# First eight expert indices from an 8x8 grid of sums, and the first query's weights in a ring slot of their own turn

## The chip, the core and the metric

The kernel runs on one core of one Trainium2 chip. The metric is the device time of one execution in microseconds; lower is better. The core's engines are named as in the profile: PE (TensorE; PEld is its weight load), DVE (VectorE), ACT (ScalarE), POOL (GpSimd) and SP (SyncE, which here only issues DMAs). Sixteen DMA engines move data between HBM and the on-chip memory; the profile lists their traffic by queue: q1 holds what SP issues, q0 what POOL issues.

## What is computed

One inference step of a two-layer decoder for 256 prompt tokens and 64 sample tokens (320 in all, D = 1024). Each layer has a mixer (gated linear attention beside a gated delta rule), a channel mixer called PEER, and a gated embedding. The change lies in PEER. Cut to that, the reference is:

```
q  = (x @ w_pq).reshape(T, 8, 2, 128)                 # 8 heads, two halves of a query
s  = einsum('thcd,hcnd->thcn', q, keys)               # 128 scores per half
sv, si = top_k(s, 16)                                 # 16 best of each half
cand     = sv[:, :, 0, :, None] + sv[:, :, 1, None, :]          # 16 x 16 sums
cand_idx = si[:, :, 0, :, None] * 128 + si[:, :, 1, None, :]
cv, ci = top_k(cand.reshape(T, 8, 256), 16)           # 16 best sums
idx  = take_along_axis(cand_idx.reshape(T, 8, 256), ci)
gate = softmax(cv)
u, v = u_tab[idx], v_tab[idx]                         # 16384 experts, rows of 1024 f32
out  = einsum('thk,thkd->td', gate * gelu(einsum('td,thkd->thk', x, u)), v)
```

With both lists in falling order, the sum of places i and j (from 0) has at least (i+1)(j+1)-1 sums that are no smaller, so the eight best sums have places below 8 in both lists.

## The kernel before

**Stages.** A layer runs through the mixer (some 260 us), then the output projection, then PEER's gathers and the gated embedding beside them (to about 1150 us in layer 0), then a short end. The tokens stand in three tiles: two of 128 prompt tokens and one of 64 sample tokens. The output projection has twelve units, (tile, block of 256 columns), in the order OUT_UNITS: the four of tile 0 first (units 0 to 3), then those of tiles 1 and 2 by turns (units 4 to 11). PE makes a unit, DVE adds it to the residual (line 1862), and unit n waits for the addition of unit n-2 less one (mix_add, line 2453).

**The early start of PEER.** PEER works in 20 steps, one per head and 128 tokens (8 heads for tile 0, 8 for tile 1, 4 for the sample tile, which carries two heads at a time). Step 0, head 0 of tile 0, starts before the projection is done: after unit 3, PE makes head 0's query for tile 0 (first_query, line 2427), ACT copies it and the scores (first_scores, line 1093), and DVE runs first_search and first_search_rest (lines 1427 and 1441) ahead of the additions of units 4 and up. first_search finds the sixteen best of each half, forms the 256 sums, takes the eight best and turns them into eight rows' indices (first_index(0)); first_search_rest takes the other eight and the gates. Each index list is passed to POOL by idx_ready. The other heads' queries are made after the projection, head 1 first (HEADS).

**The gathers.** POOL fetches, for each of the 16 rows of a step, one row of peer_u and one of peer_v per token: an indirect DMA of 128 x 4 KB (lines 793 and 802), in groups of four (a quad): four u, four v, and so on, 640 in all per layer. Eight slots of each kind exist; a u gather waits until DVE has used the slot (u_free), a v gather until PE has (v_free). Quads 0 and 1 need the first eight indices, quads 2 and 3 the second eight, quad 4 those of step 1. DVE multiplies u rows with x (dots), ACT applies gelu, DVE the gate (weigh), ACT makes a diagonal matrix of it, and PE adds the v rows (quad). PE's first quad stands between output units 9 and 10, its second behind the first full query and its scores.

**The weight ring.** Five slots of 1 MB (wring, RING = 5) take the 31 weight blocks of a layer in turn: 0 to 13 for the mixer, 14 to 17 for the output (B_OUT = 14), 18 to 26 for the queries (B_PQ = 18; 18 is head 0 for the first query, 19 to 26 are heads 1 to 7 and 0), 27 to 30 for the embedding. SP issues the loads in this order (load_block, line 554), each behind a wait until the block that held the slot has been used. Between 18 and 19 it issues the 2 MB store of the sample states (line 582). Block n goes to slot n % 5, so block 19 takes the slot of block 14, which is free when the last unit of its columns, unit 5, is made; the last block goes to slot 1.

```
elif n >= B_PQ + RING:
    sp.wait_ge(q_mm, 1 + 2 * (n - RING - B_PQ))
elif n >= B_OUT + RING:
    sp.wait_ge(mix_mm, OUT_UNITS.index((2, n - RING - B_OUT)) + 1)
```

q_mm counts queries made (1 is the first query), mix_mm the output units made. PE waits for a block in arrived (line 2007).

Of the kernel before, what the change touches and what calls it, by code (L numbers as in the profile page):

```python
# [36 lines left out]
RING = 5  # L37
# [4 lines left out]
def hybrid_trunk(nc, x_prompt, x_sample, state_gla, state_gdn, state_conv, p_prompt, p_sample,  # L42
# [38 lines left out]
    B_PLE = B_PQ + HP + 1  # L81

    def ring_slot(n):
        return 1 if n == len(blocks) - 1 else n % RING

    ctx = ExitStack()
    with ctx:
# [431 lines left out]
        def _(sp):  # L519
# [33 lines left out]

            def load_block(layer, n):
                t, c = blocks[n]
                if n == len(blocks) - 1:
                    sp.wait_ge(q_mm, 1 + 2 * HP)
                elif n >= B_PQ + RING:
                    sp.wait_ge(q_mm, 1 + 2 * (n - RING - B_PQ))
                elif n >= B_OUT + RING:  # L560
                    sp.wait_ge(mix_mm, OUT_UNITS.index((2, n - RING - B_OUT)) + 1)
                elif n >= RING:
                    sp.wait_ge(unit_mm, LAST_OF_BLOCK[n - RING] + 1)
                sp.dma_start(wring[:, ring_slot(n), :, :],
                             t[bass.ds(layer, 1), :, c:c + WCOLS].rearrange(
                                 "o (k p) n -> p (o k) n", p=P)).then_inc(w_loaded[ring_slot(n)], 16)
# [701 lines left out]
        def _(dve):  # L1268
# [129 lines left out]

            def first_index(half, picks):

                k = slice(8 * half, 8 * half + 8)
                picks.after(dve.tensor_scalar(cij[:, 0, k], ci[:, k], 4, None,
                                              ALU.logical_shift_right))
                picks.after(dve.tensor_scalar(cij[:, 1, k], ci[:, k], 15, None, ALU.bitwise_and))
                picks.settle()
                picks.after(dve.tensor_copy(cijf[:, :, k], cij[:, :, k]))
                picks.settle()
                for c in range(2):
                    picks.after(dve.tensor_tensor(
                        onehot[:, c, k, :], iota16[:, :].unsqueeze(1).to_broadcast([P, 8, TOPK]),  # L1410
                        cijf[:, c, k].unsqueeze(2).to_broadcast([P, 8, TOPK]), ALU.is_equal))
                picks.settle()
                for c in range(2):
                    picks.after(dve.tensor_tensor(
                        onehot[:, c, k, :], onehot[:, c, k, :],
                        topf[:, c, :].unsqueeze(1).to_broadcast([P, 8, TOPK]), ALU.mult))
                picks.settle()
                for c in range(2):
                    picks.after(dve.tensor_reduce(pick[:, c, k], onehot[:, c, k, :], AX, ALU.add))
                picks.settle()  # L1420
                picks.after(dve.scalar_tensor_tensor(idx_f[:, k], pick[:, 0, k], float(NK),
                                                     pick[:, 1, k], ALU.mult, ALU.add))
                picks.settle()
                dve.tensor_scalar(idx_u[:, 0, k], idx_f[:, k], table_base[:, 0:1], None,
                                  ALU.add).then_inc(idx_ready, 1)

            def first_search(picks):

                for part in range(2):
                    pick_part(0, part, False, picks)  # L1430
                    pick_part(0, part, True, picks)
                picks.settle()
                cf = cand[:, :, :].rearrange("p a b -> p (a b)")
                picks.after(dve.max(cv[:, 0:8], cf))
                picks.after(dve.tensor_copy(topf[:, :, :], topi[:, :, :]))
                picks.settle()
                picks.after(dve.max_index(ci[:, 0:8], cv[:, 0:8], cf))
                picks.settle()
                first_index(0, picks)

            def first_search_rest(picks):
                cf = cand[:, :, :].rearrange("p a b -> p (a b)")
# [542 lines left out]
        def _(pe):  # L1985
# [48 lines left out]
            for layer in range(DEPTH):  # L2034
# [460 lines left out]
                def query(hd, c, part):  # L2495

                    blk, t0 = B_PQ + 1 + POS[hd], P if hd == 0 else 0
                    if part == 0 and c == 0:
                        arrived(blk)
                    if part == 0 and POS[hd] > 0:  # L2500
                        pe.wait_ge(q_out, 1 + 2 * (POS[hd] - 1) + c + 1)
                    for k in range(4 * part, 4 * part + 4):
                        ins = mm(ps[:, 6 + c, t0:NT], wring[:, blk % RING, k, P * c:P * (c + 1)],
                                 aT[:, k, t0:NT], k == 0, k == KD - 1)
                    if part == 1:
                        ins.then_inc(q_mm, 1)
# [155 lines left out]
```

## Time and profile before

| what | value |
|---|---|
| time, median of 3 runs | 2340.55 us (2339.88 to 2340.76) |
| the profiled execution | 2345.14 us, span 2343.3 us |
| busy: PE, DVE, POOL, ACT | 1688.9, 1446.7, 1308.3, 685.1 us |
| chain that ended last, by engine | DMA 33%, PE 32%, POOL 16%, DVE 9%, issue 7%, ACT 3% |
| gathers (u and v) | 640 and 640, median 16.2 and 16.1 us from issue to landing |
| DMA traffic | 763.21 MB, mean 326 GB/s |
| loads of query weights | 18, 1 MB each, median 19.8 us to landing |

The span runs from the first to the last instruction. The DMA share of a stretch is the mean busy share of the sixteen engines; it can read a little over 1 where packets overlap. A DMA's issue on POOL or SP is not its transfer: the issue is an instruction of that engine, the packets follow.

### The profile page before, as it was taken

To read this page: it belongs to the slowest core of one execution; us is meant where nothing else is said; L and a number is where in the kernel's file an instruction comes from. 1 tells how busy PE (TensorE), PEld (TensorE's weight loads), DVE (VectorE), ACT (ScalarE), POOL (GpSimd) and SP (SyncE) were. 2 spreads that over 40 slices of the span, in tenths; PEclk is the share of its full clock that TensorE was granted. 3 is DMA by queue.
4 is the path that set the end of the run, shared out by engine and by line. 5 is a ranking of instruction groups with operands and counts; after the bars stand their busy time and mean duration, and the time that the engine had idled before them with its cause. 6 is when DMAs were issued, how large, how long until landed. Compare 5 with 4: busy or idle time off the path is not lost.

```text
span 2343.3 us, 26540 instructions
## 1 busy us (share of the span) xinstructions
PE 1688.9 (72%) x9170; PEld 895.1 (38%) x9170; DVE 1446.7 (62%) x3684; ACT 685.1 (29%) x1649; POOL 1308.3 (56%) x1393
## 2 busy tenths in 40 slices
PE   7999997775656645566799999967664566565586
PEld 5777763222112211112367687533221122111133
DVE  2555566666676776676526455656666676776665
ACT  3324332222222322222332333422221332322223
POOL 2013257667777777767400232566677777776772
PEclk9999998887678877778999999988877788767788
DMA  8321299999999999999863205999999999999995
GB/s 241 110 79 38 83 394 399 406 406 406 409 409 409 409 409 409 409 400 409 312 207 108 80 16 176 393 403 405 406 406 409 409 409 409 409 409 409 404 409 205
DMA packets 268444, 763.21 MB, mean 326 GB/s; under 512 B 27002, under 2 KB 99634, under 8 KB 268312
## 3 DMA queue, kind: packets, MB, share of 16 engines
q0 software_dynamic: 187424, 682.78, 73.8%
q1 hardware_dynamic: 80888, 78.74, 10.6%
q8 instruction: 75, 1.23, 0.2%
q14 instruction: 57, 0.47, 0.1%
HBM read 752.70 MB, written 8.72 MB: 325 GB/s over the span
## 4 chain that ended last, share of the span: by engine, by line
DMA 33%; PE 32%; POOL 16%; DVE 9%; issue 7%; ACT 3%; DVEq 0%; SPq 0%; POOLq 0%; ACTq 0%
DMA arena<-in_peer_u_dram,idx_u 32%; PE ps L1987 31%; POOL arena L793 9%; POOL arena L802 7%; DVE arena L1486 4%; ACT arena L1140 1%; DVE arena L1373 0%; DVE arena L1679 0%; DMA arena<-in_peer_v_dram,idx_u 0%; DVE wgt L1494 0%; DMA out_dram<-arena 0%; DVE arena L1682 0%; DVE top L1337 0%; DVE xn L1883 0%; ACT L878 0%
## 5 line engine op out<-in xcount | busy, mean ns | idle before, releaser
L1987 PE MATMUL ps<-arena 64*64 64x512 f32 (+6 forms) x5856 | 965.4, 675 | 600.8 <-ACT arena L1140 587.7
L1486 DVE CUSTOM_DVE_ANT_0 arena<-arena,ps 128x1024 f32<-128x1024 f32 x640 | 779.5, 1221 | 520.0 <-DMA arena<-in_peer_u_dram,idx_u 499.9
L1987 PEld LDWEIGHTS ps<-arena 64*64 64x64 f32 (+5 forms) x5856 | 373.1, 174 | 1132.1 <-issue 958.0
L802 POOL DMA_INDIRECT arena<-in_peer_v_dram,idx_u x640 | 604.5, 945 | 298.7 <-PE ps L1987 157.8
L793 POOL DMA_INDIRECT arena<-in_peer_u_dram,idx_u x640 | 608.4, 951 | 247.4 <-issue 179.3
L1987 PE MATMUL ps<-aT,wring 128*128 128x320 f32 (+1 forms) x1280 | 366.5, 442 | 2.4 <-ACT aT L1115 2.4
L1132 ACT ACTIVATE gelu<-hid 128x4 f32<-128x4 f32 x160 | 32.9, 206 | 1088.3 <-DVE hid L1486 1088.3
L1987 PEld LDWEIGHTS ps<-aT,wring 128*128 128x128 f32 x1280 | 243.4, 196 | 147.0 <-issue 58.0
L1987 PE MATMUL ps<-wring,aT 128*128 128x256 f32 (+1 forms) x1024 | 208.9, 388 | 3.3 <-ACT aT L1206 1.7
L1140 ACT ACTIVATE arena<-ident,wgt 128x128 f32<-128x128 f32 x512 | 163.5, 390 | 72.6 <-DVE wgt L1494 72.6
L1987 PEld LDWEIGHTS ps<-wring,aT 128*128 128x128 f32 (+1 forms) x1024 | 162.5, 178 | 56.3 <-issue 31.7
L693 POOL TENSOR_TENSOR arena<-xn,seqmask 64x1024 f32<-64x1024 f32 x8 | 15.6, 1945 | 235.4 <-PE ps L2120 235.0
L1132 ACT ACT_TABLE_LOAD x58 | 74.4, 1283 | 1.0
L1486 DVE DVE_READ_ACCUMULATOR2_ANT hid<- 128x1 f32 x640 | 52.6, 82 | 0.0
L1090 ACT ACT_TABLE_LOAD x40 | 51.3, 1283 | 0.7
L1679 DVE SCALAR_TENSOR_TENSOR arena<-arena,par 128x255 f32<-128x255 f32 (+2 forms) x72 | 41.3, 573 | 2.6
L1140 ACT ACTIVATE arena<-twin,wgt 128x64 f32<-128x64 f32 x128 | 34.1, 336 | 15.3 <-DVE wgt L1494 15.3
L1494 DVE TENSOR_TENSOR wgt<-gelu,gate 128x4 f32<-128x4 f32 x160 | 26.1, 163 | 9.7 <-ACT gelu L1132 4.9
L922 ACT ACTIVATE arena<-ps 128x256 f32<-128x256 f32 x24 | 9.1, 381 | 75.0 <-PE ps L1987 75.0
L1987 PE MATMUL ps<-reset,ident 128*128 128x320 f32 x66 | 21.8, 488 | 12.6 <-POOLq L673 12.6
L1718 DVE SCALAR_TENSOR_TENSOR arena<-arena,ps 64x128 f32<-64x128 f32 x24 | 8.3, 346 | 32.0 <-PE ps L1987 31.7
L1044 ACT ACTIVATE arena<-ps 128x512 f32<-128x512 f32 (+1 forms) x26 | 15.1, 580 | 43.1 <-PE ps L1987 43.1
(351 smaller groups left out, 1357.6 us busy)
## 6 DMA issues: line engine op xcount, KB each, us to landing
wring<-in_w_in_dram SPq DMA_DIRECT2D x28, 1024.0 KB, 5.8
wring<-in_w_peer_q_dram SPq DMA_DIRECT2D x18, 1024.0 KB, 19.8
arena<-in_peer_u_dram,idx_u POOLq DMA_INDIRECT x640, 16.2
arena<-in_peer_v_dram,idx_u POOLq DMA_INDIRECT x640, 16.1
wring<-in_w_out_dram SPq DMA_DIRECT2D x8, 1024.0 KB, 5.0
wring<-in_w_ple_gate_dram SPq DMA_DIRECT2D x8, 1024.0 KB, 16.7
arena<-in_state_gdn_dram POOLq DMA_DIRECT2D x2, 2048.0 KB, 18.8
out_dram<-arena SPq DMA_DIRECT2D x2, 2048.0 KB, 9.3
```

The source lines that it names most:

```text
L693: ins = pool.tensor_tensor(vmask[rows, r, :, :], v1[rows, 2, hd * P:(hd + 1) * P].unsqueeze(1).to_broadcast([64, NB, P]), seqmask[rows, :] ...
L793: pool.indirect_dma_start(urow[:, n % G, :], None, u_l, bass.IndirectOffsetOnAxis(ap=at, axis=0)).then_inc(u_loaded[n % G], 16)
L802: pool.indirect_dma_start(vrow[:, n % G, :], None, v_l, bass.IndirectOffsetOnAxis(ap=at, axis=0)).then_inc(v_loaded[n % G], 16)
L922: act.activation(raw[:, f, 0:SEQ], ps[:, b, 0:SEQ], ACT.Copy)
L1044: act.activation(slot(to[i], R)[:, :, 0:R], heads(i + 3 * (k % 2), R, R), ACT.Copy).then_inc(solve_act, 1)
L1090: act.activation(gexp[:, :], cv[:, :], ACT.Exp, bias=ncv[:, 0:1], accum_out=esum[:, 0:1]).then_inc(gate_exp, 1)
L1132: act.activation(gelu[:, step % 3, c], hid[:, step % 3, c], ACT.Gelu).then_inc(gelu_ready, 1)
L1140: act.activation(diag[:, n % G, 0:cols], unit[:, 0:cols], ACT.Copy, scale=wgt[:, step % 3, n % TOPK:n % TOPK + 1]).then_inc(diag_ready, 1)
L1486: dve.tensor_tensor_reduce(out=urow[:, n % G, :], in0=urow[:, n % G, :], in1=x_bank, scale=1.0, scalar=0.0, op0=ALU.mult, op1=ALU.add, acc ...
L1494: dve.tensor_tensor(wgt[:, step % 3, k:k + Q4], gelu[:, step % 3, k:k + Q4], gate[:, step % 3, k:k + Q4], ALU.mult).then_inc(wgt_ready, 1)
L1679: own.after(dve.scalar_tensor_tensor(out_p[:, d:], raw[:, f, 0:SEQ - d], w, out_p[:, d:], ALU.mult, ALU.add))
L1987: return pe.matmul(out, lhsT, rhs, start=start, stop=stop, skip_group_check=True)
```

## The change

It has two parts. **The search:** first_search now takes the eight best of each half, forms their 64 sums, and makes the first eight indices from those, with grids of 8 where 16 stood; its three pairs of instructions over the two lists become one each. What the other eight indices need (the cut of the scores, the second maxima, all 256 sums, the second copy of the list) has moved to first_search_rest. **The ring:** block 19 goes to slot 3, which block 18 leaves when the first query is made, and every later block goes one slot lower; SP's waits follow, and PE counts how often a slot has been loaded.

```diff
     def ring_slot(n):
-        return 1 if n == len(blocks) - 1 else n % RING
+        return n % RING if n <= B_PQ else (n - 1) % RING
+
+    def times_loaded(n):
+        return sum(ring_slot(m) == ring_slot(n) for m in range(n + 1))
...
                 t, c = blocks[n]
-                if n == len(blocks) - 1:
-                    sp.wait_ge(q_mm, 1 + 2 * HP)
-                elif n >= B_PQ + RING:
+                if n > B_PQ + RING:
                     sp.wait_ge(q_mm, 1 + 2 * (n - RING - B_PQ))
-                elif n >= B_OUT + RING:
-                    sp.wait_ge(mix_mm, OUT_UNITS.index((2, n - RING - B_OUT)) + 1)
+                elif n > B_PQ + 1:
+                    sp.wait_ge(mix_mm, OUT_UNITS.index((2, n - B_PQ - 2)) + 1)
+                elif n == B_PQ + 1:
+                    sp.wait_ge(q_mm, 1)
...
             def first_search(picks):
-                for part in range(2):
-                    pick_part(0, part, False, picks)
-                    pick_part(0, part, True, picks)
+                pick_first(0, picks)
+                few = cand2[:, 0:64]
+                picks.after(dve.tensor_tensor(
+                    few.rearrange("p (a b) -> p a b", b=8),
+                    top[:, 0, 0:8].unsqueeze(2).to_broadcast([P, 8, 8]),
+                    top[:, 1, 0:8].unsqueeze(1).to_broadcast([P, 8, 8]), ALU.add))
+                for c in range(2):
+                    picks.after(dve.max_index(topi[:, c, 0:8], top[:, c, 0:8],
+                                              scores[:, 0, c, :]))
                 picks.settle()
-                cf = cand[:, :, :].rearrange("p a b -> p (a b)")
-                picks.after(dve.max(cv[:, 0:8], cf))
-                picks.after(dve.tensor_copy(topf[:, :, :], topi[:, :, :]))
+                picks.after(dve.max(cv[:, 0:8], few))
+                picks.after(dve.tensor_copy(topf[:, :, 0:8], topi[:, :, 0:8]))
                 picks.settle()
-                picks.after(dve.max_index(ci[:, 0:8], cv[:, 0:8], cf))
+                picks.after(dve.max_index(ci[:, 0:8], cv[:, 0:8], few))
                 picks.settle()
                 first_index(0, picks)
             def first_search_rest(picks):
                 cf = cand[:, :, :].rearrange("p a b -> p (a b)")
+                for c in range(2):
+                    picks.after(dve.match_replace(s_cut[:, c, :], top[:, c, 0:8],
+                                                  scores[:, 0, c, :], LOWEST))
+                pick_second(picks)
+                pick_second_rest(picks)
+                picks.settle()
+                picks.after(dve.tensor_copy(topf[:, :, 8:16], topi[:, :, 8:16]))
                 picks.after(dve.match_replace(cand2[:, :], cv[:, 0:8], cf, LOWEST))
...
             def arrived(n):
-                pe.wait_ge(w_loaded[ring_slot(n)], 16 * (n // RING + 1))
+                pe.wait_ge(w_loaded[ring_slot(n)], 16 * times_loaded(n))
```

In first_index the two list halves are one instruction in place of two, for the comparison, the product and the sum along the list:

```diff
-                for c in range(2):
-                    picks.after(dve.tensor_reduce(pick[:, c, k], onehot[:, c, k, :], AX, ALU.add))
+                picks.after(dve.tensor_reduce(pick[:, :, k], of_list, AX, ALU.add))
```

How instructions move on DVE, from the first maxima of step 0's search on (top, topi and cv are the best scores, their places and the best sums; arena holds scores, sums and grids). Before:

```order
L1323 MAX top<-arena 128x8 x2
L1329 MATCH_REPLACE arena<-top,arena 128x128
L1331 MAX_INDEX topi<-top,arena 128x8
L1329 MATCH_REPLACE arena<-top,arena 128x128
L1331 MAX_INDEX topi<-top,arena 128x8
L1337 MAX top<-arena 128x8 x2
L1341 TENSOR_TENSOR arena<-top 128x256
L1345 MAX_INDEX topi<-top,arena 128x8 x2
L1434 MAX cv<-arena 128x8
L1435 CAST topf<-topi 128x32
L1437 MAX_INDEX ci<-cv,arena 128x8
```

Now:

```order
L1326 MAX top<-arena 128x8 x2
L1437 TENSOR_TENSOR arena<-top 128x64
L1442 MAX_INDEX topi<-top,arena 128x8 x2
L1445 MAX cv<-arena 128x8
L1446 CAST topf<-topi 128x2x8
L1448 MAX_INDEX ci<-cv,arena 128x8
```

Two cuts, two maxima and two searches have left the stretch ahead of the index; behind the first index list (L1430) the new order reads:

```order
L1430 TENSOR_SCALAR idx_u<-idx_f,table_base 128x8
L1455 MATCH_REPLACE arena<-top,arena 128x128 x2
L1340 MAX top<-arena 128x8 x2
L1344 TENSOR_TENSOR arena<-top 128x256
L1348 MAX_INDEX topi<-top,arena 128x8 x2
L1460 CAST topf<-topi 128x2x8
L1461 MATCH_REPLACE arena<-cv,arena 128x256
```

They stand there ahead of the second list of sums, which began right behind the index before. On SP, from block 18 on, with the semaphores waited for, before:

```order
L564 DMA wring<-in_w_peer_q_dram 128x8x256 [waits unit_mm]
L582 DMA out_dram<-arena 128x32x128 [waits ds_add]
L564 DMA wring<-in_w_peer_q_dram 128x8x256 [waits mix_mm] x4
L564 DMA wring<-in_w_peer_q_dram 128x8x256 [waits q_mm] x4
L564 DMA wring<-in_w_ple_gate_dram 128x8x256 [waits q_mm]
```

Now:

```order
L567 DMA wring<-in_w_peer_q_dram 128x8x256 [waits unit_mm]
L585 DMA out_dram<-arena 128x32x128 [waits ds_add]
L567 DMA wring<-in_w_peer_q_dram 128x8x256 [waits q_mm]
L567 DMA wring<-in_w_peer_q_dram 128x8x256 [waits mix_mm] x4
L567 DMA wring<-in_w_peer_q_dram 128x8x256 [waits q_mm] x3
L567 DMA wring<-in_w_ple_gate_dram 128x8x256 [waits q_mm]
```

The issues keep their order; block 19 waits for a query where it waited for an output unit, and blocks 20 to 23 have the waits that 19 to 22 had.

## Rows read from the trace of the kernel before

**Rows 1.** The page's DMA row of the 40 slices, 58.6 us each.
```profile
DMA  8321299999999999999863205999999999999995
```

**Rows 2.** Table by stage: busy us (x instructions) per engine, clock, DMA share, GB/s.
```profile
302.00:342.00 40.00, 34.96 (x203) 22.17 (x205) 22.61 (x64) 16.49 (x38) 20.59 (x21) 1.00 1.04 394
...
430.00:1000.00 570.00, 339.17 (x1988) 127.51 (x1980) 386.44 (x987) 148.82 (x392) 410.69 (x434) 0.79 1.03 408
```

**Rows 3.** SP's issues of layer 0: start, us; then line 564 from 287.5 to 350.
```profile
271.72 0.39 SPq L582 DMA_DIRECT2D out_dram<-arena  x1
287.56 80.00 SPq L564 DMA_DIRECT2D wring<-in_w_peer_q_dram  x8
...
L564 SPq DMA_DIRECT2D wring<-in_w_peer_q_dram x7: 367/368/8236, 287.6 to 348.0; - x7
```

**Rows 4.** DMA from 278 to 289 us in 40 pieces, GB/s.
```profile
GB/s 292 285 292 292 290 287 276 34 0 0 0 0 60 0 0 0 0 0 0 0 0 0 0 0 0 0 0 0 0 0 0 0 0 0 0 0 0 0 45 108
```

**Rows 5.** POOL's timeline: start, us, instruction [idle before it <- releaser].
```profile
287.69 1.04 POOL L793 DMA_INDIRECT arena<-in_peer_u_dram,idx_u  x1 [20.91 <-DVE idx_u L1424]
...
342.12 0.94 POOL L793 DMA_INDIRECT arena<-in_peer_u_dram,idx_u  x1 [4.32 <-DVE idx_u L1396]
...
1445.42 1.04 POOL L793 DMA_INDIRECT arena<-in_peer_u_dram,idx_u  x1 [20.82 <-DVE idx_u L1424]
```

**Rows 6.** DMA queues from 287.69 to 292.1 us: packets, MB, share of 16 engines.
```profile
q1 hardware_dynamic: 998, 1.01, 72.0%
q0 software_dynamic: 8, 0.03, 1.9%
```

**Rows 7.** DVE's timeline of the first search in layer 0.
```profile
279.91 0.49 DVE L1323 MAX8 top<-arena 128x8 f32<-128x128 f32 x2 [0.95 <-ACT arena L1099]
...
280.43 0.09 DVE L1329 MATCH_VALUE_LOAD arena<-top,arena 128x8 f32 x1
...
281.61 0.49 DVE L1337 MAX8 top<-arena 128x8 f32<-128x128 f32 x2
...
282.13 0.43 DVE L1341 TENSOR_TENSOR arena<-top 128x256 f32<-128x256 f32 x1
...
282.47 0.08 DVE L1345 MATCH_VALUE_LOAD topi<-top,arena 128x8 f32 x1
...
283.12 0.43 DVE L1434 MAX8 cv<-arena 128x8 f32<-128x256 f32 x1
...
284.48 0.17 DVE L1406 CAST cijf<-cij 128x16 f32<-128x16 uint32 x1
...
286.45 0.23 DVE L1424 TENSOR_SCALAR idx_u<-idx_f,table_base 128x8 uint32<-128x8 f32 x1
...
288.38 0.36 DVE L1406 CAST cijf<-cij 128x16 f32<-128x16 uint32 x1
...
291.39 0.75 DVE L1862 TENSOR_TENSOR h<-h,ps 128x256 f32<-128x256 f32 x2
```

**Rows 8.** DVE's groups by line from 279.9 to 291.4: us, mean ns.
```profile
L1323 DVE MAX8 top<-arena 128x8 f32<-128x128 f32 x2 | 0.5, 284 | 1.0 <-ACT arena L1099 1.0
```

**Rows 9.** PE's timeline, output units 7 to 9.
```profile
291.95 10.60 PE L1987 MATMUL ps<-wring,aT 128*128 128x256 f32 x48 [0.98 <-DVE h L1862]
```

**Rows 10.** ACT's timeline, the copy of the first query.
```profile
278.16 0.38 ACT L1095 ACTIVATE arena<-ps 128x256 f32<-128x256 f32 x1 [0.72 <-PE ps L1987]
```

**Rows 11.** DMA queues, first from 302 to 342, then from 343 to 348 us.
```profile
q0 software_dynamic: 3350, 12.20, 78.2%
q1 hardware_dynamic: 3478, 3.51, 25.3%
...
q1 hardware_dynamic: 929, 0.94, 56.9%
q0 software_dynamic: 250, 0.93, 48.4%
```

**Rows 12.** The page's line of SP's DMA queue, whole span.
```profile
q1 hardware_dynamic: 80888, 78.74, 10.6%
```

More of the change, by code:

```diff
@@ L1399, in first_index @@
             def first_index(half, picks):
-                k = slice(8 * half, 8 * half + 8)
-                picks.after(dve.tensor_scalar(cij[:, 0, k], ci[:, k], 4, None,
+                k, n = slice(8 * half, 8 * half + 8), 16 if half else 8
+                some = onehot[:, 0, :, :].rearrange("p k n -> p (k n)") if half == 0 else (
+                    onehot[:, :, :, :].rearrange("p c k n -> p (c k n)"))
+                some = some[:, 0:16 * n]
+                picks.after(dve.tensor_scalar(cij[:, 0, 0:8], ci[:, k], 4 if half else 3, None,
@@ L1403, in first_index @@
                                               ALU.logical_shift_right))
-                picks.after(dve.tensor_scalar(cij[:, 1, k], ci[:, k], 15, None, ALU.bitwise_and))
+                picks.after(dve.tensor_scalar(cij[:, 0, 8:16], ci[:, k], n - 1, None,
+                                              ALU.bitwise_and))
                 picks.settle()
-                picks.after(dve.tensor_copy(cijf[:, :, k], cij[:, :, k]))
+                picks.after(dve.tensor_copy(cijf[:, 0, :], cij[:, 0, :]))
@@ L1407, in first_index @@
                 picks.settle()
-                for c in range(2):
-                    picks.after(dve.tensor_tensor(
-                        onehot[:, c, k, :], iota16[:, :].unsqueeze(1).to_broadcast([P, 8, TOPK]),
-                        cijf[:, c, k].unsqueeze(2).to_broadcast([P, 8, TOPK]), ALU.is_equal))
+                picks.after(dve.tensor_tensor(
+                    some.rearrange("p (k n) -> p k n", n=n),
+                    iota16[:, 0:n].unsqueeze(1).to_broadcast([P, 16, n]),
+                    cijf[:, 0, :].unsqueeze(2).to_broadcast([P, 16, n]), ALU.is_equal))
@@ L1412, in first_index @@
                 picks.settle()
[L1413 to L1416, printed above, removed]
+                of_list = some.rearrange("p (c k n) -> p c k n", c=2, n=n)
+                picks.after(dve.tensor_tensor(
+                    of_list, of_list, topf[:, :, 0:n].unsqueeze(2).to_broadcast([P, 2, 8, n]),
+                    ALU.mult))
@@ L1417, in first_index @@
                 picks.settle()
-                for c in range(2):
-                    picks.after(dve.tensor_reduce(pick[:, c, k], onehot[:, c, k, :], AX, ALU.add))
+                picks.after(dve.tensor_reduce(pick[:, :, k], of_list, AX, ALU.add))
                 picks.settle()
@@ L1427, in first_search @@
             def first_search(picks):
-                for part in range(2):
-                    pick_part(0, part, False, picks)
-                    pick_part(0, part, True, picks)
+                pick_first(0, picks)
+                few = cand2[:, 0:64]
+                picks.after(dve.tensor_tensor(
+                    few.rearrange("p (a b) -> p a b", b=8),
[4 more added lines that the diff above has]
+                                              scores[:, 0, c, :]))
                 picks.settle()
-                cf = cand[:, :, :].rearrange("p a b -> p (a b)")
-                picks.after(dve.max(cv[:, 0:8], cf))
-                picks.after(dve.tensor_copy(topf[:, :, :], topi[:, :, :]))
+                picks.after(dve.max(cv[:, 0:8], few))
+                picks.after(dve.tensor_copy(topf[:, :, 0:8], topi[:, :, 0:8]))
                 picks.settle()
-                picks.after(dve.max_index(ci[:, 0:8], cv[:, 0:8], cf))
+                picks.after(dve.max_index(ci[:, 0:8], cv[:, 0:8], few))
                 picks.settle()
@@ L2502, in query @@
                     for k in range(4 * part, 4 * part + 4):
-                        ins = mm(ps[:, 6 + c, t0:NT], wring[:, blk % RING, k, P * c:P * (c + 1)],
+                        ins = mm(ps[:, 6 + c, t0:NT], wring[:, ring_slot(blk), k, P * c:P * (c + 1)],
                                  aT[:, k, t0:NT], k == 0, k == KD - 1)
```

## The prediction

> **What bounds the kernel.** I read the page's slices first. The DMA line [rows 1] stands at 9 from slice 6 to 19 and from 25 to 38, the two gather phases, one per layer. The table by stage [rows 2] gives a DMA share of 1.03 and 408 GB/s over 570 us deep inside one, and 1.04 and 394 GB/s while query weights come in beside the gathers; over those 570 us no engine is busy throughout (PE 339 us, POOL 411). So a layer's gather phase lasts as long as its bytes need, and its end moves only if the full stretch begins earlier, holds fewer bytes, or has holes.
>
> How it begins: SP issues the store of the states at 271.72 and block 19, the first of its next eight, at 287.56 [rows 3]. Between them the DMA rests: in the 40 pieces of 278 to 289 us the traffic is the store's end (290 GB/s to about 280), then almost nothing until 288.5 [rows 4]. POOL had idled 20.91 us for DVE's index when it issued the first gather at 287.69 [rows 5]. From then to 292.1, queue q1 (the weights) moved 998 packets and 1.01 MB, q0 (the gathers) 8 packets [rows 6]: block 19, 1.05 MB, is all but through when the first gather's packets start, 4.4 us after its issue. Layer 1 repeats it (first gather at 1445.42).
>
> **The search, part by part.** I count from start to start, so the waits between are inside [rows 7]. DVE begins at 279.91 and starts the index conversion at 286.45 (0.23 us, written at 286.68): 6.77 us. What leaves this path:
> - The cut of the two score rows. From 280.43 to 281.61 two cuts and two searches take 1.18; two searches alone take 0.65 (282.47 to 283.12); the cuts are 0.53.
> - The second maxima, 281.61 to 282.13: 0.52. Their two searches: 0.65.
> - 64 sums for 256, in the sum, the maximum and the search. A maximum over 128 columns takes 284 ns [rows 8], over 256 0.43 us (283.12), so 192 columns are about 0.20 us; three times 0.60.
> - One 128-wide instruction for two, in the comparison, the product and the reduction. A pair of that width takes 0.49 (279.91), one 0.28; three times 0.21 are 0.63.
>
> Together 2.93 us. If a 64-wide instruction cost what a 128-wide one does, and a merged pair saved half, it would be 2.4; with every wait a little shorter, 3.2. I take **2.9**, since each term is a row's own interval. The first gather is then issued at 284.8, its packets start at 289.2.
>
> What comes behind the first index: the cuts, second maxima and their searches (1.70), the 256 sums (282.13 to 282.47: 0.34) and one more small copy (0.1); the three pairs become one 256-wide instruction each (0.49 to 0.43: -0.2). So 1.9 us more between the first index and the addition of unit 4 at 291.39, and the whole search ends 1.0 us earlier. The copy of the index pairs took 0.17 at 284.48 and 0.36 at 288.38, once gathers were being issued, and more such work runs beside them now: 0.3 taken off, 0.7 left. PE waited 0.98 us for that addition [rows 9], so its chain (units 7 to 11, transposes, first full query, scores, step 1's index) gains 0.7, with bounds 0 and 1.0. The second eight indices, two quads later on POOL, have over 10 us to spare.
>
> **The ring.** Block 19 now waits for the first query, whose result ACT copies at 278.16 [rows 10], in place of output unit 5. On SP it stands behind the store alone, which was issued 6 us before that; behind it stands block 20, whose wait is the event that released block 19 so far (287.56). All of block 19 moves into the idle pieces of [rows 4], 5 us before the first gather needs the engines: cost nothing, and if it came late it would cost up to its own 3.3 us (below). Block 20 takes block 19's place, and 21 to 23 go one unit earlier; they stay inside the full stretch either way, as do the wait of block 30 and the order of the rest. No other queue is passed, and the waits of 280 to 350 us list none of PE's for a weight block.
>
> So at the moment the gathers' packets start, what is left to move is the same as before: 640 gathers of 0.52 MB and blocks 20 to 30 (block 20 has a few per cent done). That moment comes 2.9 us earlier. The two parts don't add up. With the old ring the earlier gathers would only share the engines with block 19, and no byte would be done sooner; with the old search block 20 would pass where block 19 did, which is worth its time, and the search then adds a few tenths and PE's 0.7.
>
> **The hole before gather 33.** POOL can issue 32 gathers (u and v of the first 16 rows) before it waits for step 1's index; the next u gather goes out at 342.12 [rows 5], its packets would start 4.4 later, at 346.5. Until then the DMA can move those 32 and blocks 20 to 24 (25, the seventh of the stretch, goes out at 348.0 [rows 3]). In 343 to 348 us q0 had 48.4% where it held 78.2% in 302 to 342, and q1 56.9% for 25.3% [rows 11]: the gathers ran thin, waiting weights filled in, nothing stood still. After the change: 16.8 and 5.2 MB are 22.0 MB, at 394 GB/s [rows 2] 55.9 us; from 289.2, less 0.1 for block 20's lead and 0.3 more because the last half megabyte is weights alone, all is moved at 345.3. A block takes, by the page's q1 line [rows 12], 0.106 x 2343.3 us / 78.74 MB x 1.05 MB = 3.3 us against 2.6 at the gathers' 408 GB/s, hence the 0.3. Gather 33's packets come at 346.5 - 0.7 = 345.8. Idle: about **0.5** per layer; with no shift of PE's chain 1.2, with 1.0 of it 0.2.
>
> The Trainium skill, page DMA: Bandwidth & Descriptors, section Specifications, holds that transfers of 512 B and up run at line rate; the weights' rows are 1 KB. By that a block would move like gathers, the 0.3 would go, the engines would rest 0.8 instead of 0.5, and the sum below would be 0.6 us less; the q1 line speaks for the longer time, and I go by it.
>
> **Sum.** 2.9 + 0.1 (block 20's lead) - 0.5 = 2.5 us per layer, twice: 5.0 us. The profiled execution took 2345.14 us, 4.6 over the median of 2340.55; the sum is a difference, so 2340.1 there and **2335.5** for the median. A measurement here can tell 0.2%, 4.7 us, from no change; the forecast lies only just beyond.
>
> **Rivals.**
> - *The hole swallows more.* PE's chain doesn't move, and the engines rest 1.2 us or more before gather 33; with the search at 2.4 us that is 1.3 us per layer, 2338.0. For: [rows 11] show the gathers already ran thin there. Against: the 0.98 us that PE waited for DVE. 0.22.
> - *The earlier start is absorbed.* Later in the phase something other than transfers sets the pace, or POOL's buffers do: no change, 2340.5. For: PE is busy for 35 of the 40 us from 302 to 342. Against: DMA share 1.03 over 570 us, PE busy for 339 of them [rows 2]. 0.09.
> - *The ring gains on its own.* If the engines were already full when block 19 ran, taking it out gives its 3.3 us as well as the 2.9: 6 per layer, 2328.5. Against: [rows 6], where q1 is at 72.0% and no gather runs beside it. 0.03.
> - *Slower.* Blocks 20 and 21 now move beside the first eight gathers, and PE's first quad, between output units 9 and 10, needs the eighth. If weights took half the engines, eight gathers would need 20.5 us (8 x 0.524 MB at 204 GB/s) from 289.2, and the eighth would land about 310. PE comes to the quad at 302.5 (291.95 + 10.60 [rows 9]); less the three rows before it, about 5 us are lost. Gather 33 would come 5 us late with few weights left to cover it, and 5 less 2.9 is a loss of 2 per layer: 2344.5. It decides from a share of about 40% for the weights. Against: 25.3% in [rows 11], by which eight take 13.7 us (12.20 MB in 40 us are 305 GB/s) and the eighth lands at 302.9; before, with the engines to themselves, 10.3 us from 292.1 made 302.4 at best. 0.05.
>
> **How the numbers follow.** The forecast has 0.61. The likeliest is 2335.5; the bounds of the search (2.4 to 3.2) and of the idle time (0.2 to 1.2) give 1.3 to 3.1 per layer, 2338.0 to 2334.4. I widen by half a microsecond, about half the spread of the runs shown, to 2333.9 and 2338.5, which leaves the absorbed, the slower and the 6 us case outside. Faster by over 0.2% needs 2.35 per layer: most of the forecast and the 6 us case, 0.55; within 0.2%: the rest of it, the hole and the absorbed case, 0.39; slower 0.06.
>
> **What would show it.** First gather 2.9 us earlier after the start of the search (4.8 for 7.8); block 19's issue near 278.3 and the 280 to 285 us pieces no longer empty; DMA share over 1.0 from 289.5; PE's wait for unit 4's addition under 0.5; gather 33 some 0.7 earlier and the share near 0.9 in the 343 to 348 us stretch; each layer's last gather 2.5 earlier against its start. It is wrong if the DMA share falls well below 1 ahead of gather 33, or if the last gather is not earlier by what the first one is.

## The result, and the profile after

Eleven runs of each kernel, side by side: 2334.92 us median (2331.09 to 2341.86) for 2340.76 before; the ratio, taken over all the runs, is 0.9969, 95% interval 0.9960 to 0.9977. Of 2340.55 us that is 7.3 us less (5.4 to 9.4), where 5.0 was forecast: 2333.3, 0.6 under the range's lower end. The two medians alone differ by 5.8 us, which would lie inside the range; a second set of runs (E4 below) gives 7.5 (4.7 to 10.1). The direction and the place were right. The size was short, and by little; the traces show a larger error in how it came about.

The profiled executions differ by more, 2343.3 and 2329.4 us of span, and some of that is not the change's. The search starts at 279.91 before and at 276.17 after, though nothing ahead of it was edited. The table by stage of two stretches of the mixer (us, busy us per engine, clock, DMA share, GB/s), first before, then after, shows TensorE's granted clock between its two levels, 1.2 and 2.4 GHz, nearer to the upper one in the second execution:

```profile
150.00:160.00 10.00, 10.00 (x68) 9.54 (x68) 2.96 (x10) 3.92 (x9) 0.70 (x1) 0.75 0.32 105
160.00:170.00 10.00, 10.00 (x42) 6.85 (x42) 2.53 (x8) 0.44 (x1) 3.08 (x2) 0.74 0.01 2
```

```profile
150.00:160.00 10.00, 10.00 (x77) 8.60 (x77) 3.83 (x12) 3.41 (x7) 3.13 (x2) 0.87 0.31 107
160.00:170.00 10.00, 10.00 (x48) 7.14 (x48) 1.39 (x4) 0.88 (x3) 0.64 (x1) 0.96 0.00 0
```

So everything below counts from the start of the search in its own layer: 279.91 and 1437.72 us before, 276.17 and 1428.72 after.

**The search.** DVE's timeline of the changed kernel, for [rows 7]:

```profile
276.17 0.49 DVE L1326 MAX8 top<-arena 128x8 f32<-128x128 f32 x2 [0.95 <-ACT arena L1102]
...
279.82 0.23 DVE L1430 TENSOR_SCALAR idx_u<-idx_f,table_base 128x8 uint32<-128x8 f32 x1
...
286.45 0.75 DVE L1880 TENSOR_TENSOR h<-h,ps 128x256 f32<-128x256 f32 x2
```

From the first maxima to the index conversion 3.65 us, where [rows 7] have 6.54: 2.9 less. To the addition of unit 4 it is 10.28 for 11.48: 1.2 less.

**The ring.** SP's timeline: the store, block 19 and block 20, for [rows 3]. Block 19 is issued 1.8 us ahead of the search, block 20 where block 19 stood, 7.64 us behind its start.

```profile
267.98 0.39 SPq L585 DMA_DIRECT2D out_dram<-arena  x1
274.41 0.37 SPq L567 DMA_DIRECT2D wring<-in_w_peer_q_dram  x1
...
283.81 0.37 SPq L567 DMA_DIRECT2D wring<-in_w_peer_q_dram  x1
```

**The first gather.** POOL's timeline: the first gather, then gather 33 of layer 0 and of layer 1, for [rows 5]. Behind it the queues in the 4.41 us from the first gather's issue, for [rows 6]:

```profile
281.05 1.04 POOL L796 DMA_INDIRECT arena<-in_peer_u_dram,idx_u  x1 [18.02 <-DVE idx_u L1430]
...
337.13 0.94 POOL L796 DMA_INDIRECT arena<-in_peer_u_dram,idx_u  x1 [4.32 <-DVE idx_u L1399]
...
1490.98 0.94 POOL L796 DMA_INDIRECT arena<-in_peer_u_dram,idx_u  x1 [4.32 <-DVE idx_u L1399]
```

```profile
q0 software_dynamic: 176, 0.66, 53.0%
```

This row is the surprise. [Rows 6] had 8 packets of the gathers in the same time; here there are 176. The traffic in 40 pieces, from 1.91 us ahead of the search's start to 9.09 behind it as in [rows 4], shows the rest of the DMA engines (the time in which they stand idle) shrunk to ten pieces of 0.275 us, and the gathers' first packets at 282.8, **1.8 us** after the issue, where 4.4 had been read before:

```profile
GB/s 294 287 289 290 251 261 227 214 201 212 283 309 328 350 372 369 395 380 369 127 104 7 0 0 0 0 0 0 0 0 0 209 89 74 223 387 447 417 209 149
```

**What was moved.** The table by stage from 2 us ahead of the search's start to 16 behind it (18 us) in layers 0 and 1; first before, then after:

```profile
277.91:295.91 18.00, 16.55 (x84) 14.34 (x84) 16.07 (x60) 5.05 (x8) 6.39 (x7) 1.00 0.52 178
1435.72:1453.72 18.00, 16.89 (x86) 14.64 (x86) 15.71 (x60) 5.06 (x8) 6.47 (x7) 1.00 0.52 177
```

```profile
274.17:292.17 18.00, 17.53 (x90) 15.40 (x90) 16.22 (x58) 5.05 (x8) 8.62 (x9) 1.00 0.83 268
1426.72:1444.72 18.00, 17.53 (x90) 15.42 (x90) 16.22 (x58) 5.05 (x8) 8.70 (x9) 1.00 0.82 268
```

268 GB/s over 18 us are 4.8 MB, 178 are 3.2. The 1.6 MB are 4.0 us of work at the 394 to 408 GB/s of [rows 2]. They arrive at the end: the last gather of layer 0 is issued at 1145.33 before, 865.4 us after the search's start, and at 1137.43 after, 861.3 us; in layer 1 it is 865.4 and 862.1. POOL's timeline, before, then after:

```profile
1145.33 0.94 POOL L802 DMA_INDIRECT arena<-in_peer_v_dram,idx_u  x1 [0.31 <-issue]
```

```profile
1137.43 0.94 POOL L805 DMA_INDIRECT arena<-in_peer_v_dram,idx_u  x1 [0.30 <-issue]
```

**PE's chain.** The 0.98 us that PE waited for unit 4's addition [rows 9] are gone: PE's timeline joins units 4 to 9 (16 matmuls each) in one stretch. Below it the first full query, in layer 0 and in layer 1:

```profile
276.71 20.90 PE L2005 MATMUL ps<-wring,aT 128*128 128x256 f32 x96
...
315.31 8.88 PE L2005 MATMUL ps<-aT,wring 128*128 128x320 f32 x32 [1.18 <-ACT aT L1118]
...
1467.85 10.57 PE L2005 MATMUL ps<-aT,wring 128*128 128x320 f32 x32 [1.17 <-ACT aT L1118]
```

Gather 33 goes out 60.96 us after the search's start in layer 0 (62.21 before) and 62.26 in layer 1 (62.84 before). The table by stage of the 12 us from 60 us after the start shows what the later index of layer 1 costs (layer 0, then layer 1):

```profile
336.17:348.17 12.00, 11.36 (x72) 6.36 (x65) 9.77 (x21) 3.86 (x11) 8.45 (x9) 1.00 1.04 394
1488.72:1500.72 12.00, 11.36 (x77) 5.99 (x76) 10.35 (x22) 5.13 (x16) 7.51 (x8) 1.00 0.96 346
```

48 GB/s less over 12 us are 0.58 MB, 1.4 us.

### The profile page after: what moved, and what is told of

The parts are those of the page before. It is cut to its first block, busy times and chain, and to the rows that moved or that the text cites. A ratio compares the mean times of both kernels' runs of the same rounds, so it can differ in the third digit from the quotient of the medians.

```text
span 2329.4 us, 26532 instructions
## 1 busy us (share of the span) xinstructions
PE 1689.8 (73%) x9170; PEld 893.3 (38%) x9170; DVE 1444.7 (62%) x3676; ACT 685.4 (29%) x1649; POOL 1309.6 (56%) x1393
## 4 chain that ended last, share of the span: by engine, by line
PE 33%; DMA 33%; POOL 16%; DVE 8%; issue 7%; ACT 3%; DVEq 0%; SPq 0%; POOLq 0%
DMA arena<-in_peer_u_dram,idx_u 33%; PE ps L2005 33%; POOL arena L796 9%; POOL arena L805 7%; DVE arena L1504 3%; ACT arena L1143 1%; DVE arena L1697 0%; DVE arena L1376 0%; DVE wgt L1512 0%; DVE arena L1700 0%; DVE xn L1901 0%; ACT L881 0%; DVE top L1326 0%; ACT xn L1109 0%; PE ps L2013 0%
## 5 line engine op out<-in xcount | busy, mean ns | idle before, releaser
L1376 DVE TENSOR_TENSOR arena<-iota,cijf 128x512 f32<-128x512 f32 x38 | 26.7, 702 | 1.3
## 6 DMA issues: line engine op xcount, KB each, us to landing
arena<-in_peer_v_dram,idx_u POOLq DMA_INDIRECT x640, 15.9
```

What stands on the lines that cost most here:

```text
L1376: picks.after(dve.tensor_tensor(onehot[:, :, :, :].rearrange("p c k n -> p (c k) n"), iota16[:, :].unsqueeze(1).to_broadcast([P, 2 * TOPK, ...
```

## The experiments

Theory A, formed on the profile after: of the 4.4 us only 1.8 (2.1 in my first reading, which the expectations quote) are the issue's own, the rest was a wait behind block 19; and a layer gets shorter by what its engines have moved ahead of the full stretch. Theory B is the prediction's. The others stand with the runs. All runs in one table; the MB come from the table by stage over the same 18 us, the last two columns count from the search's start, layer 0 / layer 1. The packets' time is read where the first few of them set in; a lone first one comes up to 0.2 us sooner.

| kernel | ratio to before (95%) | first gather: issue to packets, us | MB in 18 us | gather 33 issued | last gather issued |
|---|---|---|---|---|---|
| before | 1 | 4.3 / 4.4 | 3.2 / 3.2 | 62.2 / 62.8 | 865.4 / 865.4 |
| changed | 0.9969 (0.9960 to 0.9977) | 1.8 / 1.8 | 4.8 / 4.8 | 61.0 / 62.3 | 861.3 / 862.1 |
| E1 ring alone | 0.9976 (0.9965 to 0.9987) | 4.3 / 4.4 | 4.2 / 4.2 | 62.4 / 62.9 | 862.2 / 862.3 |
| E2 search alone | 0.9987 (0.9978 to 0.9996) | 1.8 / 1.8 | 3.7 / 3.9 | 62.2 / 61.0 | 864.9 / 864.3 |
| E3 block 19 later | 1.0022 (1.0013 to 1.0031) | 1.8 / 1.8 | 2.5 / 2.3 | 62.4 / 62.6 | 869.0 / 868.8 |
| E4 changed again | 0.9968 (0.9957 to 0.9980) | 1.8 / 1.8 | 4.7 / 4.7 | 62.3 / 61.3 | 862.6 / 860.0 |
| E5 block 20 early | 0.9945 (0.9932 to 0.9959) | 1.8 / 1.8 | 5.6 / 5.8 | 62.5 / 63.0 | 859.7 / 860.4 |
| E6 step 1's index early | 0.9963 (0.9949 to 0.9976) | 1.95 / 1.8 | 4.6 / 4.9 | 58.3 / 57.5 | 862.0 / 860.4 |
| E7 E5 and E6 | 0.9935 (0.9921 to 0.9948) | 1.8 / 1.8 | 5.8 / 5.8 | 56.9 / 58.8 | 858.2 / 857.9 |
| E8 block 20 later | 0.9981 (0.9972 to 0.9990) | 1.8 / 1.8 | 4.4 / 4.6 | 61.0 / 62.2 | 862.2 / 862.0 |
| E9 E7, old search | 0.9960 (0.9946 to 0.9974) | 4.2 / 4.4 | 5.3 / 5.3 | 58.2 / 59.0 | 859.4 / 859.5 |
| E10 E5, block 20 at the index | (one execution) | 3.6 / 3.6 | 5.5 / 5.5 | 62.4 / 61.8 | 859.4 / 860.6 |

The gains of the last column, both layers together, agree with the timed ratios within the interval or (E8) just beside it, and they are free of what the mixer's clock does to whole executions. One profile still can't tell a difference of a microsecond: the changed kernel and E4 are the same kernel, and their last gathers are 1.3 us apart in layer 0 and 2.1 in layer 1.

**E1, the ring alone; E2, the search alone; E4, both.** E1 keeps `first_search` and `first_index` of before and takes the other hunks of the diff; E2 does the reverse.

```diff
 E1:  ring_slot, times_loaded, load_block, arrived, query of the change
-     first_search, first_search_rest, first_index of the change
 E2:  first_search, first_search_rest, first_index of the change
-     ring_slot, times_loaded, load_block, arrived, query of the change
```

> The new ring with the old search. Before: the first gather's packets come 4.4 us after its issue and 12.0 us after the search starts; the DMA engines rest 9.1 us between 2 us ahead of the search's start and 16 us behind it. Theory A (of the 4.4 us only 2.1 are the issue's own, the rest is spent behind the weight block issued just ahead; what counts is the engines' rest): block 20 now stands in block 19's place, so the packets still come 4.4 us after the issue, but block 19's 3.3 to 3.7 us leave the rest, about 5.5 us stay, each layer is 3.3 to 3.7 us shorter, 7 us in all: 2333.5. Theory B (the prediction's: the 4.4 us are the issue's own): the same place, a block's time of 2.6 to 3.3 us per layer: 2334 to 2335.4. Theory C (the ring makes the whole gain, because it takes the block out of the first gathers' way): packets 2.1 us after the issue, 4.9 us per layer: 2331.

> The new search with the old ring. Theory A: the first gather is issued 4.9 us after the search starts, ahead of block 19, so its packets come 2.1 us after the issue, at 7.0; the rest of the engines falls from 9.1 to about 7.2 us, each layer is 1.8 to 2.0 us shorter, 3.7 us in all: 2337. Theory B: the packets come 4.4 us after the issue, at 9.3, block 19's at 8.7 as before, so no byte is done sooner: 2340.6, layers within 0.3 us of before. Theory C: as B, 2340.6.

> The changed kernel as it is, beside the others on one chip. Theory A: the rests of the two parts add up: packets 7.0 us after the search starts, rest 3.6 us, each layer 4.9 us shorter, near the sum of the ring alone (3.5) and the search alone (1.9) less what is lost ahead of gather 33. Theory B: the two do not add; the changed kernel gains no more per layer than the ring alone by over 0.5 us. Theory C: the same as the ring alone within 0.3 us per layer.

The table by stage of layer 0 in E1, then in E2:

```profile
277.79:295.79 18.00, 16.54 (x84) 14.34 (x84) 15.92 (x60) 5.05 (x8) 6.39 (x7) 1.00 0.72 236
```

```profile
278.00:296.00 18.00, 17.53 (x90) 15.49 (x90) 16.22 (x58) 5.05 (x8) 8.63 (x9) 1.00 0.63 205
```

E1 takes 3.1 to 3.2 us off a layer by the last gathers, inside B's 2.6 to 3.3 for the block and just under A's 3.3 to 3.7 (timed 5.6 us in all, 3.0 to 8.2), and the gathers still wait 4.3 us: block 20 stands in block 19's place. E2 tells A from B. The first gather, issued ahead of block 19, has its packets after 1.8 us, and a layer is 0.5 to 1.1 us shorter; timed 3.0 us in all (0.9 to 5.1), where B had none. A's 1.8 to 2.0 per layer was too much by the last gathers, though not outside the timed interval. In E4 the profiled layers gain 2.8 and 5.4 us, in the changed kernel's own profile 4.1 and 3.3; the mean, 3.9, is the sum of E1's 3.1 and E2's 0.8, and A's 4.9 was too much. In bytes, too, E1's 1.0 MB and E2's 0.6 make the 1.6 of the change. So the parts add up as far as these profiles can tell, and theory C, which gave the ring everything, falls with E1.

**E3, block 19 issued 8 us later, in the kernel before.** It moves beside the gathers instead of ahead of them.

```diff
-                    sp.wait_ge(mix_mm, OUT_UNITS.index((2, n - RING - B_OUT)) + 1)
+                    sp.wait_ge(mix_mm, OUT_UNITS.index((2, max(n - RING - B_OUT, 1))) + 1)
```

> The kernel before, but block 19 waits for output unit 7 in place of 5 (so it is issued with block 20, some 8 us behind the first gather). Theory A: the first gather's packets come 2.1 us after its issue, 9.9 us after the search starts, and the engines rest 0.8 to 1.2 us more than the 9.1 of before, since nothing moves until then: each layer 1 us longer, 2342.6. Theory B: packets 4.4 us after the issue, 12.0 after the search starts, rest 12: each layer 3 us longer, 2346.5. Theory C: the gathers, no longer behind the block, finish sooner, each layer 2.3 us shorter: 2336.

Queues in the 4.4 us from the first gather's issue:

```profile
q0 software_dynamic: 175, 0.65, 54.1%
```

The table by stage over the 18 us, layers 0 and 1:

```profile
275.51:293.51 18.00, 16.54 (x84) 14.34 (x84) 16.25 (x60) 5.06 (x8) 6.39 (x7) 1.00 0.45 138
1437.35:1455.35 18.00, 16.88 (x86) 14.63 (x86) 16.25 (x60) 5.05 (x8) 6.47 (x7) 1.00 0.45 130
```

With nothing ahead of it the gather of the kernel before has its packets after 1.8 us too: the 4.4 were not the issue's own. The DMA share falls from 0.52 to 0.45, 1.3 us more rest, near A's 0.8 to 1.2 and far from B's 3. The time alone would speak for B: 5.1 us longer in all (3.0 to 7.3), and 3.6 and 3.4 by the last gathers, where A had 1 per layer and B 3. It is the packets and the rest that decide. The bytes explain most of the loss: 0.7 and 0.85 MB less than before in the 18 us are 1.8 and 2.1 us, and by 400 us after the start 1.0 and 1.2 MB are missing, 2.5 and 3.0 us. The engines don't only start 1 us later, the first gathers alone also move thinly (below). What is left, 1.1 and 0.4 us, is no more than two profiles of one kernel differ by.

**E8, block 20 later in the changed kernel**, by the same edit, so that the first gathers have no weights beside them.

```diff
-                    sp.wait_ge(mix_mm, OUT_UNITS.index((2, n - B_PQ - 2)) + 1)
+                    sp.wait_ge(mix_mm, OUT_UNITS.index((2, max(n - B_PQ - 2, 1))) + 1)
```

> The changed kernel, but block 20 waits for output unit 7 in place of 5, so no weights move beside the first gathers. Theory A (bytes moved by 16 us after the search's start decide): run E3's gathers, alone, moved 1.8 MB in their first 6.5 us; by that and 0.41 MB per us behind, 4.6 MB are moved by 16 us for the changed kernel's 4.6 to 4.8, so each layer is 0 to 0.5 us longer, 2335, though the eighth gather lands about 4 us sooner than its 22.3 to 22.8 us. Theory F (the gathers start slowly because block 20 runs beside them): 5.2 MB by 16 us, each layer 1 us shorter, 2332.5. Theory G (a block that comes later costs its own time whatever the engines move, as 2.7 us per layer in run E3 may suggest): 2.5 us per layer longer, 2339.5.

By the trace as A had it: 0.2 to 0.3 MB less, and the last gathers 0.6 us later than the mean of the changed kernel's. Timed, it takes 4.4 us less than before (2.3 to 6.6), 2.9 more than the changed kernel, where A had 0 to 1; G's 2339.5 would be 1.1 less than before and lies outside the interval. Theory F, which had it faster than the changed kernel, falls, G too. Weights beside the first gathers cost nothing; they use what the gathers leave.

**E5, block 20 early.** The raw keys' 1 MB is free from the last key's turn (its transposition) until the embedding's projection is loaded; block 20 goes there and every later block of queries goes one event earlier.

```diff
+        w_spare = view(26880, KD, WCOLS)
...
+                elif n == B_PQ + 2:
+                    sp.wait_ge(key_T, 4)
...
+                held = w_spare if n == B_PQ + 2 else wring[:, ring_slot(n), :, :]
```

> The changed kernel, with block 20 loaded into the 1 MB that the raw keys leave when the last of them is turned (0.6 us after the search starts), and each later block of queries one event earlier. Theory A (what counts is how many bytes the engines have moved by 16 us after the search starts, 4.6 to 4.8 MB in the changed kernel for 3.15 before): block 20 fills the 3 us in which the engines still rest, 5.5 to 5.7 MB are moved by then, each layer is 2 to 2.5 us shorter than the changed kernel's, 2330 in all. Theory D (whatever comes earlier is lost again ahead of gather 33, whose index PE and DVE make no sooner): the engines rest 2 us more between 56 and 80 us after the search's start, and the time is the changed kernel's, 2334.7. Theory E (a block just ahead of the first gather makes its packets wait again): packets 4 us after the issue for 2.1, the first eight gathers land 2 us later, layers within 0.5 us of the changed kernel's.

The tables by stage, first the 18 us, then the 12 us from 60 us after the start, layers 0 and 1 each:

```profile
275.45:293.45 18.00, 17.53 (x90) 15.40 (x90) 16.22 (x58) 5.06 (x8) 8.64 (x9) 1.00 0.99 313
1428.91:1446.91 18.00, 17.53 (x90) 15.41 (x90) 15.95 (x58) 5.06 (x8) 8.71 (x9) 1.00 0.99 321
337.45:349.45 12.00, 11.36 (x77) 6.01 (x76) 10.48 (x22) 5.33 (x16) 7.39 (x8) 1.00 0.97 354
1490.91:1502.91 12.00, 11.36 (x74) 6.08 (x77) 10.17 (x21) 5.77 (x16) 6.84 (x8) 1.00 0.91 324
```

The rest of the engines is filled (share 0.99 for 0.83), 5.7 MB are moved for 4.8, and the kernel takes 12.9 us less than before (9.6 to 15.9). The first gather's packets come after 1.8 us, so theory E falls. Against the changed kernel that is 5.6 us in all, where A had 4 to 5; the last gathers are only 1.8 and 1.1 us ahead of its mean. A part is lost again ahead of gather 33, as theory D feared for all of it: 354 and 324 GB/s, where layer 0 of the changed kernel had 394. In this profile TensorE's first full query took 10.57 and 10.42 us in the two layers.

**E6, step 1's index early; E7, with E5.** Step 1 takes the new search too, so its first eight indices go out ahead of the other eight; POOL's waits count one index list more.

```diff
-                for part in range(4):
-                    pick_part(1, part, False, picks)
-                    pick_part(1, part, True, picks)
+                first_search(picks, 1)
+                first_search_rest(picks, 1)
```

> The changed kernel, with the new form of the search for step 1 too, so that its first eight indices go out some 4 us sooner. Theory A: gather 33 is issued 57 us after the search starts for 61 to 62.3, the engines' rest between 56 and 80 us (0, 0.7, 0.5 and 0.1 us in the four layers seen of the changed kernel) is gone, each layer 0.3 us shorter on average and at most 0.7: 2334.1, within the measurement of the changed kernel. Theory D: the index is what holds the phase from then on, each layer 2 us or more shorter: 2330.5. Theory E: no rest to take away and 2 us more of search ahead of the next products: no change or 1 us longer, 2335.5.

> The last two together. Theory A: 2.3 us per layer from block 20 and the rest ahead of gather 33 gone whatever TensorE's clock does: 2329.5, layers 2.5 us shorter than the changed kernel's. Theory D: 4 us per layer, since only now can the earlier bytes be kept: 2326.5, while block 20 alone gave nothing. Theory E: 2334 to 2336.

The 12 us from 60 us after the start in E7, layers 0 and 1:

```profile
336.03:348.03 12.00, 9.94 (x68) 5.50 (x60) 11.31 (x25) 5.71 (x16) 8.95 (x11) 1.00 1.04 401
1488.06:1500.06 12.00, 9.95 (x62) 5.42 (x61) 11.32 (x28) 5.51 (x14) 9.20 (x10) 1.00 1.03 407
```

Gather 33 goes out 3 to 6 us sooner and the stretch is full in both layers, also in layer 1, where the query again took 10.57 us. Alone (E6) that is worth 1.4 us in the ratio, inside the measurement, as A had it; its last gathers, at 862.0 and 860.4, are 0.3 us ahead of the changed kernel's on average, so D's 2 us per layer are not there. With block 20 early it keeps what E5 lost: E7 takes **15.2 us less than the kernel before** (12.2 to 18.5), 2326.82 us median, twice the change's gain. Against the changed kernel that is 4.0 us per layer by time and 3.5 by the last gathers: D's number, and more than A's 2.5, whose 2329.5 lies outside the interval. The other half of D, that block 20 alone gives nothing, fell with E5.

**E9, E7 with the old first search.**

```diff
-                        first_search(picks)
-                        first_search_rest(picks)
+                        old_search(picks)
+                        old_search_rest(picks)
```

> Run E7 (new ring, block 20 early, step 1's index early) with the old first search in step 0. Theory A: the weights fill the rest until 7.3 us after the search's start whichever search it is; with the old one the gathers come at 9.5 and the engines rest some 2 us more than in E7, 5.2 MB are moved by 16 us for 5.8, each layer is 1.4 to 1.6 us longer than E7's: 2329.8. Theory D (the search's gain is full only where the rest is gone): 2.9 us per layer longer, 2332.6. Theory H (with weights to fill the rest, an earlier gather moves no byte sooner): no longer than E7, 2326.8.

By its last gathers it loses 1.2 and 1.6 us to E7, A's number; by the times 5.9 us in all, between wide intervals (five runs each), where A had 3. Theory H falls: the search is worth something also where the ring leaves no rest. In bytes it is 0.5 MB here and 0.6 in E2; whether it is worth more here, 1.4 us per layer for 0.8, two profiles can't tell. D's 2.9 is not excluded by the times; the trace speaks against it.

**E10, E5 with block 20 issued when the index is written**, about 1 us ahead of the first gather.

```diff
                 elif n == B_PQ + 2:
                     sp.wait_ge(key_T, 4)
+                    sp.wait_ge(idx_ready, 1)
```

> Run E5 with one wait more: block 20 is issued only when the first index list is written, so about 1 us ahead of the first gather, with its packets running from about 2 us ahead of the time at which the gather's own would start (1.8 us after the gather's issue, by the runs so far). Theory J (a block that has started moving ahead of the first gather's packets holds them until it is through): packets 3 to 3.5 us after the issue, and few of them (under 60) within 4.4 us of it. Theory K (only a block issued in the same tenth or two of a microsecond as the gather holds it; else the two share the engines): packets 1.8 us after the issue, over 100 within 4.4 us, in run E5 173 and 166.

Queues in the 4.4 us from the first gather's issue:

```profile
q1 hardware_dynamic: 1040, 1.05, 78.1%
q0 software_dynamic: 66, 0.27, 17.4%
```

J: the block (1.05 MB) passes ahead of the gathers, whose packets come 3.65 us after the issue; when the very first one starts, at 3.52 us, 0.98 MB of the block have gone. There are 66 gather packets in this time, and 46 in layer 1, where J had under 60 and K over 100. In this run, as in E1 and E9, a block issued just ahead of a layer's first gather passes all but whole before that gather's packets move.

## Why the prediction was right or wrong

- **What bounds the kernel**: right. A layer follows the bytes moved ahead of the full stretch in all ten variants, from 2.3 MB (868.8 us to the last gather) to 5.8 (857.9): a straight line through the 24 layers of the table, 2.8 us per MB, misses none by more than 1.8 us, and what is lost ahead of gather 33 is in that.
- **The search**: 2.9 us to the first index was forecast and measured. To its end I had forecast 1.0 us, and taken 0.3 off for slower copies; it was 1.2, and no copy was slower (the second took 0.18 us, not 0.36).
- **The step that failed: "The first gather is then issued at 284.8, its packets start at 289.2."** It carries over the 4.4 us of [rows 6] as if they were the issue's own. [Rows 6] showed block 19 passing in exactly that time, and I used that to say that the block was out of the way, not to ask what the gather did meanwhile. Measured, the gather's own part is 1.8 us. So the packets came 5.4 us earlier against the search's start, not the 2.9 that the sum begins with. The Trainium skill, page DMA: Bandwidth & Descriptors, section Specifications, puts the first byte of a DMA from GpSimd at about 1 us; the trace shows 1.8, and either says that 4.4 held a wait.
- **"The two parts don't add up"** fell with it. The search alone was to move no byte sooner; it moved 0.6 MB more in the 18 us (E2), because the first gather now passes ahead of block 19. The rival in which the ring gains on its own beside the search (0.03) had the right direction for the wrong reason: the engines weren't full when block 19 ran, the gathers were waiting for it.
- **The 5.4 us aren't kept in full.** By 16 us after the search's start they are 1.6 MB, 4.0 us, since the first gathers run thinly; what is lost ahead of gather 33 comes off: 3.9 us per layer by the last gathers, 3.6 by the ratio, for the 2.5 of the sum. That the time came out so near the forecast is in part luck: of the 2.5 us that its first term lacked, the thin start, which it did not have, took 1.4 back.
- **The hole**: 0.5 us was forecast in both layers. In the changed kernel's profile it is none in layer 0, where the full query takes 8.88 us, and 1.4 in layer 1, where it takes 10.57. TensorE's clock sets gather 33's index: over the kernels with the new search in step 0 alone (changed, E2, E4, E5, E8, E10) the gather goes out at 60.97 to 61.85 us behind a query of 8.88 us, and at 62.18 to 63.02 behind one of 10.42 to 10.57. At equal clock gather 33 moved 1.25 us (layer 0), for 0.7: the 0.98 us of [rows 9] came back whole.
- **A block's price**: the 0.6 us that hung on it can't be told from these runs. [Rows 11] themselves give 25.3% of 40 us for 3.51 MB, 3.0 us for a block beside gathers, between the 3.3 of the sum and the 2.6 of the page's rule.
- **The ring's cost**: right, nothing. Block 19 is through before the first gather, and no later block is waited for.
- **Slower by weights beside the first gathers**: E8 removes them and gains nothing, and in the changed kernel PE goes from unit 9 through the first quad to unit 10 without a wait.

## What to carry to other kernels

A latency read where another transfer passes at the same time is not the operation's own; look for a place where nothing is ahead of it before carrying it over. Where a phase is bound by its bytes, count the bytes that have moved by a fixed moment behind the edit, and price each part by that: an earlier start, a block moved into a rest and a hole that opens later then stand in one unit. When the start is improved, look at once for the next place where the engines run dry, and free both together (E7), as either alone gives less.

## What the runs showed of the hardware

- A layer's first gather has its packets 1.8 us after its issue (once 1.95) in seven kernels, 4.2 to 4.4 where a weight block is issued 0.05 to 0.15 us ahead of it (before, E1, E9), 3.65 where the block is issued 0.9 us ahead (E10). In the full stretch the two queues run side by side, 78.2% and 25.3% [rows 11]. The Trainium skill, page DMA: Bandwidth & Descriptors, section Queues, rings and completion order, says that each engine takes turns between the queues that have work, packet by packet. The full stretch agrees; a layer's first gather that starts behind a block does not, and there the measurement decides. Why the start differs stays open: no trace here shows whether the gather's packets were ready while the block moved.
- Gathers that start on empty engines run thinly: with the 16 DMA engines free, E3 moved 175 packets, 0.65 MB, in the 4.4 us from the issue, so 250 GB/s in the 2.6 us that packets ran; in the kernel before, where the gathers had queued up behind block 19, the traffic stood at 401 to 418 GB/s from 293 us on, when the block was through. An early start is worth less than its time.
- The same 32 matmuls of the first full query take 8.88 or 10.57 us. The table by stage of the changed kernel around them, layer 0 and layer 1, shows the clock in layer 0 at its upper level (2.4 GHz) throughout, and in layer 1 at 0.91 of it on average, so for a part of these 20 us at the lower one, 1.2 GHz; in both layers PE had waited 1.70, 1.1 and 1.2 us just ahead of it.

```profile
300.00:320.00 20.00, 16.03 (x86) 12.08 (x79) 10.70 (x20) 9.79 (x19) 12.90 (x13) 1.00 1.04 394
1452.00:1472.00 20.00, 16.03 (x85) 11.62 (x75) 10.16 (x20) 9.79 (x19) 13.13 (x14) 0.91 1.04 394
```
